# Seven products in place of eight for 24 of 32 up-projection tiles, and an MLP in eight interleaved chunks

## The diff under test

**Seven products.** Up tiles 8 to 31 are done in 12 pairs a layer. A pair is 1024 x 256 weights times 1024 x 544 activations, cut in 2 x 2 blocks: 512 rows by 128 weights, and 512 rows by 272 columns. Seven block products take the place of eight (Winograd's form of Strassen's scheme), each 4 row blocks x 3 = 12 matmuls of 272 columns, 84 in all, where two tiles had 96. Products run in one PSUM bank each (`PX`), the fifth to seventh on top of the first, third and fourth. Sums of weight blocks are needed (`b_sum`, `c_sum`, DVE), each with its own split (`a_hi`... `d_lo`), sums of the results (`w_mix`, `T`), and once a layer sums of activation blocks: ACT writes full-precision `h_full` in 16 pieces, DVE makes four `mix_f`, ACT rounds and DVE subtracts.

**Eight chunks.** The MLP runs in chunks of 512 features (4 up tiles). After each pair of up tiles come two down tiles of the chunk before. A down tile now holds 512 rows x 256 outputs, so it makes two output column tiles of 24 matmuls each (m = 0, 1); DVE copies or adds each to `Y` after its column (`add_column`), eight times over in place of two. `u_lo` of the chunks done in pairs is made by DVE, not by POOL.

```diff
-                for c in range(2):
-                    if c == 1:
-                        up_four(l, c, 0)
-                    with pe.Fori(1, 4) as r:
-                        up_four(l, c, r)
...
+                for q in range(2):
+                    for i in range(4 + 2 * q, 6 + 2 * q):
+                        n = up_tile(l, i)
+                        if i == 6:
+                            pe.wait_ge(column_added, down_no(l, 0, 1) + 1)
+                        gemm(n, H, 0, i % 2, n.value - (2 if i == 6 else 1))
...
+                    down(l, 0, 2 * q)
+                    down(l, 0, 2 * q + 1)
+                for c in range(2, 8):
+                    for q in range(2):
+                        fast_pair(l, c, q)
+                        down(l, c - 1, 2 * q)
+                        if c < 7 or q == 0:
+                            down(l, c - 1, 2 * q + 1)
+                for d in range(3):
+                    down(l, 7, d)
                 down_end(l)
```

In `down` on PE each column waits for DVE, as does the first plain work after the passage:

```diff
+                for m in range(2):
+                    o = [PJ[:, m, h, 0:HT] for h in range(2)]
+                    if c == 0 and d in (0, 2):
+                        pe.wait_ge(evacuated, n.value - 1 + m)
+                    elif m == 0:
+                        pe.wait_ge(column_added, free)
+                    else:
+                        pe.wait_ge(evacuated, n.value - (0 if c == 7 or d % 2 else 2))
```

The loads of SP follow the new order (pair g+2's two raw tiles stand behind the second down tile of group g+1, which waits until PE has done the one before it in that slot):

```diff
+            def load_up(l, i):
+
+                n = up_tile(l, i)
+                if i > 9:
+                    sp.wait_ge(w_lo_ready, up_tile(l, i - 2 + (i + 1) % 2).value + 1)
+                else:
+                    sp.wait_ge(tile_done, n.value - WR + 1)
```

More of the change, by code:

```diff
@@ L201, in hybrid_encoder @@
         r2q = at("r2q", [P, NT], F32, R_AT + 4576 + 4 * TILE)
+        first_product = at("first_product", [P, HT], F32, arena["rs"][0])
+        a_lo = at("a_lo", [P, 2, 4, P], F32R, R_AT)
+        b_lo = at("b_lo", [P, 2, 4, P], F32R, R_AT + 4096)
+        b_sum = at("b_sum", [P, 2, 4 * P], F32, R_AT + 4096)
+        c_lo = at("c_lo", [P, 2, 4, P], F32R, R_AT + 8192)
+        c_sum = at("c_sum", [P, 2, 4 * P], F32, R_AT + 8192)
+        d_hi = at("d_hi", [P, 1, 4, P], F32R, S_AT + 12288)
         x_in = at("x_in", [P, 5, KT * P], F32, BIG)
@@ L981, in down_end, with down_column @@
-            def down_end(l):
-                U_ = (u_hi, u_lo)
-                for half in range(2):
-                    n = mlp_tile(l, 1, 28, half)
-                    gemm(n, U_, 8 * half, 0, n.value - 2 if half == 0 else 0, first=half == 0, end=half == 1)
-                n, n1 = mlp_tile(l, 1, 28, 2), mlp_tile(l, 1, 28, 3)
+            U = (u_hi, u_lo)
+            def down_column(n, o, c, m, hc, ks=range(4), start=True, stop=True):
+                for at_, k in enumerate(ks):
+                    w = (w_hi[:, n.hi, 2 * k + m, :], low(n)[:, 2 * k + m, :])
+                    for a, b in ((0, 0), (0, 1), (1, 0)):
+                        for half, cc in hc:
+                            mm = pe.matmul(o[half], w[a], U[b][:, 4 * (c % 2) + k, cc], start=start and at_ + a + b == 0, stop=stop and at_ == 3 and a == 1)
+                return mm
@@ new lines, in part_rest @@
+            def part_rest(l, c, q, which):
+                g = pair_no(l, c, q)
+                if which < 3:
+                    dve.wait_ge(part_hi_ready, 3 * g + which + 1)
+                else:
+                    dve.wait_ge(w_hi_ready, up_tile(l, 4 * c + 2 * q + 1).value + 1)
+                lo, hi = ((a_lo, a_hi), (b_lo, b_hi), (c_lo, c_hi), (d_lo, d_hi))[which]
+                full = (w_quarters[:, 0:2, :], b_sum[:], c_sum[:], w_quarters[:, 3:4, :])[which]
+                i = dve.tensor_tensor(lo[:], full.rearrange("p g (k n) -> p g k n", k=4), hi[:].bitcast(F32), ALU.subtract)
+                if which < 3:
+                    i.then_inc(part_lo_ready, 1)
+                else:
+                    i.then_inc(w_lo_ready, 2)
@@ L1945, in down_end @@
             def down_end(l):
[L1947 to L1948 removed]
                 if l < DEPTH - 1:
                     split_lo(pair_tile(l + 1, 0, 0))
[L1951 removed]
+                f_last(l, 6, 0)
                 y_sum(l, 1, 5)
```

591 lines of the change are left out of this document (406 added, 185 removed).

## What the kernel has to compute

```
f = jnp.square(jax.nn.relu(_rms(x, p['g_mlp_pre']) @ p['w_up'])) @ p['w_down']
x = x + _rms(f, p['g_mlp_post'])
```

## Where the time went without the edit

| | us |
|---|---|
| three runs | 2022.38, 2021.5, 2019.04 (median 2021.5) |
| span of the profiled execution | 2018.6 |
| PE busy | 1975.9 (98%) |
| DVE busy | 1072.3 (53%) |
| ACT busy | 955.6 (47%) |
| POOL busy | 279.1 (14%) |

### Its profile

One profiled execution on the slowest core, in us unless ns is written; L12 is line 12 of the kernel. 1 busy time (PEld: TensorE's weight loads), 2 busy tenths in 40 slices (PEclk: granted clock), 3 DMA queues, 4 the chain that ended last, 5 costly groups with the idle time before them and its releaser, 6 DMA issues.

```text
span 2018.6 us, 38666 instructions
## 1 busy us (share of the span) xinstructions
PE 1975.9 (98%) x15630; PEld 1929.2 (96%) x15630; DVE 1072.3 (53%) x1986; ACT 955.6 (47%) x1503; POOL 279.1 (14%) x306
## 2 busy tenths in 40 slices
PE   7999999999999999999989999999999999999997
PEld 7999999999998999999989999999999999999997
DVE  6657575765437432333467676767644464224334
ACT  5466666565236431342365757565732554213333
POOL 4312121100101200120041212120001012002100
PEclk9999999999999999999999999999999999999999
DMA  5323232322332323232323232322223323233331
GB/s 136 107 60 105 63 100 69 83 71 78 93 95 70 87 84 93 84 94 84 98 60 98 64 100 72 99 76 75 74 84 94 95 65 92 84 92 86 90 88 67
DMA packets 308455, 172.00 MB, mean 85 GB/s; under 512 B 7592, under 2 KB 303872, under 8 KB 308320
## 3 DMA queue, kind: packets, MB, share of 16 engines
q1 hardware_dynamic: 300768, 155.47, 27.0%
q0 software_dynamic: 7520, 14.59, 2.6%
q10 hardware_dynamic: 32, 0.04, 0.0%
HBM read 158.86 MB, written 11.21 MB: 84 GB/s over the span
## 4 chain that ended last, share of the span: by engine, by line
PE 81%; ACT 9%; DVE 6%; issue 3%; DMA 1%; SPq 0%; ACTq 0%; DVEq 0%
PE PJ L698 65%; PE PJ L710 3%; PE PJ L880 3%; PE PX L908 2%; ACT w_hi L1136 2%; PE PX L926 1%; DVE w_lo L1611 1%; PE PX L946 1%; DVE T L1722 1%; PE PX L962 1%; PE PX L710 1%; DMA w_raw<-in_w_in 1%; DVE uc L1855 1%; ACT L1353 1%; DVE Y L1643 1%
## 5 line engine op out<-in xcount | busy, mean ns | idle before, releaser
L1611 DVE TENSOR_TENSOR w_lo<-w_raw,w_hi 128x1024 fp32r<-128x1024 f32 x284 | 384.2, 1356 | 371.5 <-ACT w_hi L1136 370.4
L698 PE MATMUL PJ<-h_hi,w_hi 128*128 128x272 f32 x2304 | 489.9, 294 | 2.6 <-DVE T L1722 1.9
L698 PE MATMUL PJ<-h_hi,w_lo 128*128 128x272 f32 x2304 | 474.8, 288 | 0.0
L698 PE MATMUL PJ<-h_lo,w_hi 128*128 128x272 f32 x2304 | 473.8, 287 | 0.0
L1136 ACT ACTIVATE w_hi<-w_raw 128x1024 fp32r<-128x1024 f32 x284 | 297.6, 1051 | 233.4 <-DMA w_raw<-in_w_down 116.9
L698 PEld LDWEIGHTS PJ<-h_hi,w_hi 128*128 128x128 f32 x2304 | 359.3, 189 | 12.8 <-issue 9.5
L698 PEld LDWEIGHTS PJ<-h_lo,w_hi 128*128 128x128 f32 x2304 | 360.7, 188 | 0.0
L698 PEld LDWEIGHTS PJ<-h_hi,w_lo 128*128 128x128 f32 x2304 | 359.5, 189 | 0.0
L698 PE MATMUL PJ<-u_hi,w_hi 128*128 128x272 f32 x960 | 198.4, 288 | 0.0
L698 PE MATMUL PJ<-u_hi,w_lo 128*128 128x272 f32 x960 | 197.4, 288 | 0.0
L698 PE MATMUL PJ<-u_lo,w_hi 128*128 128x272 f32 x960 | 197.1, 287 | 0.0
(11 more groups left out here) (351 smaller groups left out, 3595.4 us busy)
## 6 DMA issues: line engine op xcount, KB each, us to landing
w_raw<-in_w_in SPq DMA_DIRECT2D x110, 512.0 KB, 3.8
w_raw<-in_w_down SPq DMA_DIRECT2D x64, 512.0 KB, 3.8
w_raw<-in_w_up SPq DMA_DIRECT2D x62, 512.0 KB, 4.1
w_raw<-in_w_branch_attn SPq DMA_DIRECT2D x16, 512.0 KB, 3.8
w_raw<-in_w_branch_lru SPq DMA_DIRECT2D x16, 512.0 KB, 3.8
w_raw<-in_w_out SPq DMA_DIRECT2D x16, 512.0 KB, 3.8
out_prompt_k<-stage POOLq DMA_DIRECT2D x16, 256.0 KB, 2.8
out_prompt_v<-GA POOLq DMA_DIRECT2D x8, 512.0 KB, 4.5
```

What stands on the lines that cost most here:

```text
L698: mm = pe.matmul(PJ[:, buf, half, 0:HT], w[a], src[b][:, k0 + k, HT * half:HT * half + HT], start=first and k == 0 and a + b == 0, stop=en ...
L1611: dve.tensor_tensor(low(n)[:], raw(n), w_hi[:, n.hi, :, :].bitcast(F32), ALU.subtract).then_inc(w_lo_ready, 1)
```

## A guess before measuring

PE alone was taken to bound the MLP. 2018.6 - 35.8 + 1.5 + 30.8 + 12.3 + 8.3 = 2035.7 us span, with 2.9 more for the median: 2038.6 us; own range 2029 to 2047 (0.64), outer range 2014 to 2056.

## Timing with the edit

New time over old: 1.0084, so slower.

The changed kernel takes 2038.8 us (median of four runs, 2036.3 to 2042.4) against 2021.9 us before on the same chip: a ratio of 1.0084, with a 95% interval from 1.0068 to 1.0099. It is slower by 0.8%, as forecast (2038.6). The fewer matmuls are all there; what they save is spent again, mostly while TensorE waits for its two helpers.

The account below looks back on a forecast made before the run.

Parts of the forecast that it names:

- 288 matmuls: MLP pairs: 24 pairs save 12 matmuls each at 0.1245 us, 35.8 us less.
- surcharge of a pair: Pair products write one bank in a row, costing 0 to 0.001 us for each of 2016 matmuls: 1.5 us taken.
- stops, plain part: Beginning of each layer's MLP: five PE stops of 3.6, 4.5, 2.6, 2.4 and 2.3 us, 30.8 us in both layers.
- repeated part: Groups of a pair and two down tiles: column 3 waits for column 1's add, 22 x 0.56 = 12.3 us.
- ends of the layers: Late splits hold PE: 6.4 us in layer 0, 1.1 in layer 1, extra halves on DVE 0.8; together 8.3 us.
- clock: Stops may halve PE's clock; hidden behind later releases but for 0.4 us; if never hidden, five falls add 14 us.
- the walk: Plain part followed in program order from up tile 4's start; PE goes on at about 18.5, 26.0, 31.6, 37.0, 58.2 us.
- Loads: Two raw tiles a pair, wanted by b_sum 11.1 us later, take 8.7 us, hidden; strictly in series, 11 us more.
- Helpers keep up: Rival: DVE and ACT finish before PE needs them, so PE doesn't stop; 1987 us, chance 0.12 (anything below 2012).
- Half of it: Rival: beginning stops exist, but repeated part's DVE is 0.5 us quicker and the end overlaps; 2021 us, chance 0.12.
- the dear one: Rival: loads in series (+11 us) or clock falls exposed (+14 us); 2050 to 2056 us, chance 0.12.

Follow-up runs that it names:

- doubled product: Kernel with all three reorderings, the first of each pair's seven products issued twice (288 matmuls more): 2026.5 us, ratio 1.0021.
- the reordered end: Changed kernel with only the end of each layer reordered (splits ahead of squares, ready columns' sums and adds ahead of late splits): 2032.1 us, ratio 1.0048.
- the two runs: On the kernel with all three reorderings: pairs' products interleaved over two banks, 1992.0 us; down tiles' matmuls in the pairs' order of weights, 1993.0 us.
- best kernel: Changed kernel with all three reorderings (plain part, add of column 1 ahead of c_lo, end of the layer): 1992.6 us, ratio 0.9848.
- ScalarE's half of the reordering: Changed kernel with only ScalarE's order in the plain part changed, next down tiles' splits ahead of pair preparation: 2022.5 us, ratio 1.0000.
- VectorE's half: Changed kernel with only VectorE's order in the plain part changed, ScalarE keeping its order: 2022.4 us, ratio 0.9996.
- two fillings: 24 unused matmuls per filled stop: with ScalarE's half of the reordering, second down tile, 2023.8 us; in the changed kernel, first and third stops, 2041.1 us.
- add of column 1: Changed kernel with VectorE adding column 1 of the first down tile ahead of c_lo in the repeated part: 2031.5 us, ratio 1.0044.

## Looking back

### Why the prediction was right, and where its sizes were off

The mechanism held at the places that it named. For the changed code the sum came within 1 us, partly because errors of single terms cancelled. That the median came within 0.2 us of the forecast is luck: the forecast was 2035.7 us for the profiled span and 2.9 more for the median; the profiled span was 2038.7, 4.0 us of its growth in unchanged code, and the median stands 0.1 above it. In us, for both layers:

| term | predicted | measured | from |
|---|---|---|---|
| 288 matmuls | -35.8 | -35.9; 36.5 for as many added | matmul count, doubled product |
| surcharge of a pair | 1.5 (0 to 2) | 2.1 | 24 x 0.086 |
| stops, plain part | 30.8 (25 to 34) | 32.2 | 64.19 and 65.74 against 48.86 |
| repeated part | 12.3 (0 to 22) | 8.0 | 251.45 and 251.41 for 11 groups against 247.42 |
| ends of the layers | 8.3 (2 to 12) | 9.7 | what is left of each MLP: 7.5 and 2.2 |
| clock | 0.4, not in the sum | 1.6 inside the 32.2, 1.9 inside the 9.7 | 7.77 for 6.21 once, 4.76 for 2.83 once |
| sum | 17.1 | 16.1 | +9.97 and +6.13 |

The ends of the layers are what the other terms leave, so the measured column sums up by construction; the reordered end gave 6.7 us of the 7.5 in layer 0 back.

- **The surcharge** came out at the top of its range. Its reason, one bank in a row, was at best a part of it: weights that change more often, which the prediction did not think of, fit the two runs only together with the bank.
- **The stops of the plain part** came at the forecast places, PE going on within 0.6 us of the walk. The first is 2.92 for 3.6, since PE went on 0.5 us sooner and an idle time begins only at the modelled end of the matmul before. The second and third look smaller in the waits (2.81 and 0.72 for 4.5 and 2.6), but with the half clock ahead of each (1.8) they make 4.6 and 2.5: an idle time alone understates a stop.
- **The repeated part** is the term most off: 0.36 us a group instead of 0.56. The sign that the prediction named, 22 waits of about 0.5 us, shows as 0.3 us of idle time of PE's weight loads; PE itself has no such wait in the list. DVE began its last sum of results 0.12 us sooner than the 0.25 behind the last matmul that I took, and the seven steps down to the add were each a little shorter: it ends at 19.5, not 19.8. A term that is a small difference of two long rows has a large relative error; bounds of 0 to 22 were right to be that wide.
- **The end of layer 0** was 7.5 for 6.8, that of layer 1 2.2 for 1.5. In layer 0 that is two errors that offset each other: the two waits were 0.73 and 4.46 us for 1.1 and 5.3, but behind the second the clock fell, 24 matmuls of 256 columns took 4.76 us where 24 take 2.83, and DVE's next emptying (1020.20) starts when they end, so these 1.9 us are paid. In the best kernel 0.9 and 1.3 us of the ends remain. What holds them there wasn't tried.
- **The clock.** The prediction had the falls behind the first two stops hidden by the next release, and they are. Two others are paid. The one behind the fifth stop, where nothing later is late, it didn't have at all: 1.6 us in one layer of two. The one at the end of layer 0, 1.9 us, it named but left out of the sum. The Trainium skill, "TensorE: Matmul & The Clock Gate", section "Why this matters for your kernels", tells to leave no such gaps; by that rule alone five falls would have cost 14 us. Falls did follow these stops in the trace, but a fall costs only what no later wait covers. With ScalarE's half of the reordering the cover is gone, and 3.6 us are paid; with VectorE's half the fall mostly takes the place of a wait.
- **Loads** were hidden as said: two raw tiles issued together at 736.73 landed after 5.2 to 6.3 us, and `b_sum` starts at 747.23.
- **The rivals.** "Helpers keep up" was priced at 1987. With the three orders put right the same arithmetic runs in 1992.6, so that rival was a state that this arithmetic can reach with other orders, not the one the kernel was in. "Half of it" failed since both stops that it doubted were there; the dear one failed since the loads were hidden and only 3.5 of its 14 us of clock were exposed.

### What to carry to other kernels

When matmuls are traded for work on VectorE and ScalarE, go through their orders at each place where the pattern changes (its first use, its steady state, its end), and put what TensorE needs next ahead of what it needs later: here the same instructions in another order were worth 46 us, more than the 36 that the arithmetic saved. Low busy shares of the helpers are no evidence that they keep up. Each helper's order is worth mending by itself: each half of the reordering gave about half of the whole, and little of either was lost to the other. Before trusting a test, look in its trace for where the edit landed: of the two fillings here one sat at another stop than was meant.

### What the runs showed of the hardware

- The same stop isn't always followed by the same clock. The stop of 2.4 us at the end of the plain part stands in twelve places (two layers of six kernels). In seven of them 48 matmuls behind it took 7.7 to 7.8 us, in five 6.2. In the changed kernel and the two that leave its plain part alone (add of column 1; end of the layer) it was one layer of two each time; with ScalarE's half neither layer; in the two filled kernels both. That filling one stop brought on the fall at the next would fit the last three kernels, but with one layer in two falling where nothing was filled, it isn't shown.
- A fall came behind stops of 2.42 to 2.92 us, and it could be kept off by matmuls in the stop (granted clock 1.00 for 0.64).
- Unchanged code differs by steps of 1.5 us between profiled executions, each of another program. A tile of 48 matmuls early in layer 1's mixer took 6.00 us before and 7.55 us in the best kernel, whose mixer is the same. Before:

```profile
1121.80:1127.90 6.10, 6.10 (x50) 6.07 (x49) 1.92 (x2) 4.10 (x6) 2.61 (x2) 1.00 0.09 26
```

and in the best kernel:

```profile
1106.30:1113.90 7.60, 7.60 (x50) 7.60 (x49) 1.92 (x2) 4.10 (x6) 2.58 (x2) 0.78 0.07 20
```

Same instructions, granted clock 0.78 for 1.00. The stretch between the MLPs took 599.8 us in the profiled execution before and 601.5 to 603.3 in the twelve others. Two profiled spans so can't tell changes of 3 us; the cut at instants around the changed code can, and that is how the terms above were measured.
